# Latents of a paged cache: turned on TensorE after one load, or loaded a second time in blocks and turned on VectorE

## The chip, the cores and the metric

The kernel runs on one core of a Trainium2 chip. The metric is the device time of one launch in microseconds; the profile is one execution of the same program, with its own time beside it.

## What is computed

One inference step of a hybrid layer with two head groups: multi-head latent attention (8 heads of 64) and RWKV-7 (8 heads of 64). It serves 512 prompt rows and 8 sequences of 4 new rows, which attend to 4096 past positions each, kept in pages of 128 positions. A page holds latent rows of 256 numbers and rotary keys of 32. Keys and values of the past aren't stored; they come out of the latents, and the keys are normed per head:

```python
def _decompress(c_kv, w_ukv, g_kn):
    kv = jnp.einsum('btc,chd->bthd', c_kv, w_ukv)
    return _rmsnorm(kv[..., :NOPE], g_kn), kv[..., NOPE:]

def step(carry, phys):                                   # one page of each sequence
    c_blk = cache_ckv[layer, phys]
    kp_blk = cache_kpe[layer, phys]
    kn_blk, v_blk = _decompress(c_blk, w_ukv, g_kn)
    return _merge(carry, _attn_partial(qn, qp, kn_blk, kp_blk, v_blk, None)), None
```

Everything is in float32. The prompt's own attention is causal, in blocks of 128 rows. A projection of 1024 rows of weights stands in front, an output projection, a gate and an embedding behind.

## The kernel before, in words

The past is read as a stream of 64 steps of four pages each (`NSTEP`, `GT`), and a step has four slots. The instruction order of every engine is written out by hand. Each engine has a generator for the stream (`pages_sp`, `pages_pe`, `pages_act`, `pages_dve`), and the other stages call `on_pe.go(n)` and its like to place n slots of the stream between their own instructions (`Stream`, L156). So the stream runs beside five stages: the end of the preparation, the RWKV chunks of the prompt (68 slots), the sample sequences (23), the prompt's latents and queries (35), the prompt's attention (34), and then it runs alone for about 92 slots. What is left (output projection, gates) follows the stream.

In a step the stream does this:

- SyncE looks up four page numbers (`page_numbers`, L414), waits until a ring slot is free, and requests four pages of latents (L422, 32 partitions by 4 rows by 256 columns each) and four of rotary keys (L437). `on_sp` (L690) sets how far SyncE runs ahead; rings have four slots. SyncE takes its instructions strictly in order.
- TensorE turns the latents, so that their 256 columns lie on partitions: eight transposes of 128 x 128 in two runs (`turn_c`, L455). VectorE copies the first run out of PSUM (L618), ScalarE the second (L543), both into `c_T`.
- TensorE multiplies `c_T` by the key weights `wk`, a slot at a time (`norms`, L500); ScalarE squares (L554), VectorE sums the squares (L627). It also makes the scores (`dots`, L468 and L472; VectorE copies them, L622), turns scales and weights (L480, L484), and two steps later multiplies the weights by the latents in their first layout (`values`, L489).

At the start SyncE requests the four tiles of x, the sample and the state, then two chunks of the input weights (L718 to L725). TensorE turns the tiles (L1289) and projects them (L1304). ScalarE cuts `wk` out of `wukv` with a copy (L829). Between stages stands `recycle()`: it frees the stage's semaphores and holds all engines at a barrier (L1508, L1892, L2173, L2434). In the prompt's attention TensorE adds the causal mask with a second matmul by the identity (L2560), and VectorE then takes the row maximum (`top_of`, L2781).

```python
page = page_numbers(u)                                   # L429: four loads from SBUF
if u >= RING:
    sp.wait_ge(vv_ps, u - RING + 1)                      # the values that read this slot
    sp.sem_inc(slot_taken, 1)
if u >= ahead_pages:
    latent_pages(u, page)
```

Of the kernel before, what the change touches and what calls it, by code (L numbers as in the profile page):

```python
# [131 lines left out]
RING = 4  # L132
# [3 lines left out]
SEQ_SLOTS = 23  # L136
# [53 lines left out]
def build(nc, io):  # L190
    top = ExitStack()
    with top:
# [62 lines left out]
        r_ring = place("r_ring", [P, RING, GT * ROPE])  # L255
# [113 lines left out]
        ahead_pages = 3  # L369

        def w_due(n):
# [13 lines left out]
         pn_sh, pn_sb, pnt_ps, pnt_sb, av_ps, av_sb, wk_cut, tanh_done, z_ps, z_sb) = sems(*(  # L385
            "l_rms c_norm ct_ps ct_act ct_dve qkv_ps q_sb kv_sb q_sq k_sq h_sum h_rms q_n pe_n kr_done kh_done "
            "qt_ps qt_act qt_dve h_ref qg_sb wk_ps wk_sb qgt_ps qgt_sb qp_ps qp_sb qr_ps qr_sb sn_ps sn_sb snt_ps "
            "pn_sh pn_sb pnt_ps pnt_sb av_ps av_sb wk_cut tanh_done z_ps z_sb").split())
# [5 lines left out]
        def big(b):  # L394
# [10 lines left out]
        (ring_ready, slot_taken, k0_ps, k0_sb, k1_ps, k1_sb, tn_ps, tn_sb, rp_ps, rp_sb, no_ps, no_sb, red_sb,  # L405
         ri_sb, scale_sb, scale_ps, mul_sb, top_sb, al_sb, eq_sb, ew_ps, ew_sb, vv_ps, acc_sb, dve_a) = kept_sems(*(
            "ring_ready slot_taken k0_ps k0_sb k1_ps k1_sb tn_ps tn_sb rp_ps rp_sb no_ps no_sb red_sb "
            "ri_sb scale_sb scale_ps mul_sb top_sb al_sb eq_sb ew_ps ew_sb vv_ps acc_sb dve_a").split())
        c_in = kept_sems("c_in0", "c_in1", "c_in2", "c_in3")
# [15 lines left out]

        def pages_sp():
            sp = nc.sync
            for u in range(NSTEP):
# [6 lines left out]
                for x in range(GT):  # L435
                    p4 = slice(32 * x, 32 * x + 32)
                    sp.dma_start(r_ring[p4, u % RING, :],  # L437
                                 io["cache_kpe"][bass.ds(page[x], 1)].rearrange("o (p t) c -> (o p) (t c)", t=GT)
                                 ).then_inc(r_in[u % RING], 16)
                yield  # L440

        def pages_pe():
            pe = nc.tensor

            def turn_c(u, k):
                if k == 0:
                    pe.wait_ge(c_in[u % RING], 16 * GT * (u // RING + 1))
                    if u == 1:
                        pe.wait_ge(k1_sb, 1)
                    if u >= 2:  # L450
                        pe.wait_ge(rp_sb, u - 1)
                else:
                    pe.wait_ge(k0_sb, u + 1)
                for t in range(GT):
                    mm = pe.transpose(PS[:, TURN, t * P:(t + 1) * P], c_ring[:, u % RING, t, k * P:(k + 1) * P], ident)  # L455
                mm.then_inc((k0_ps, k1_ps)[k], 1)

            def turn_r(u):
                pe.wait_ge(r_in[u % RING], 16 * GT * (u // RING + 1))
                if u + 1 < NSTEP:  # L460
                    pe.wait_ge(k1_sb, u + 2)
                else:
                    pe.wait_ge(rp_sb, u)
                pe.transpose(PS[:, TURN, 0:P], r_ring[:, u % RING, :], ident).then_inc(tn_ps, 1)
# [21 lines left out]
            def values(u):  # L486
                pe.wait_ge(ew_sb, u + 1)
                for t in range(GT):
                    mm = pe.matmul(PS[t * QH:(t + 1) * QH, MISC, at_v], ew[:, t * QH:(t + 1) * QH],  # L489
                                   c_ring[:, u % RING, t, :], start=True, stop=True)  # L490
                mm.then_inc(vv_ps, 1)

            def norms(u, t):
                v = u * GT + t
                if t == 0:
                    pe.wait_ge(k1_sb, u + 1)
# [7 lines left out]
            pe.wait_ge(ring_ready, 1)  # L504
            turn_c(0, 0)
            turn_c(0, 1)
            for u, t in slots:
                ahead = u + 1 < NSTEP
                if t == 0:
                    if ahead:  # L510
                        turn_c(u + 1, 0)
                    if u >= 2:
                        turn_weights(u - 2)
                if t == 1:
                    if ahead:
                        turn_c(u + 1, 1)
                    if u >= 2:
                        values(u - 2)
# [19 lines left out]
        def pages_act():  # L538
            act = nc.scalar

            def turned_c(u):
                act.wait_ge(k1_ps, u + 1)
                nc.scalar.copy(c_T[:, u % 2, 1, :], PS[:, TURN, :]).then_inc(k1_sb, 1)  # L543

            def turned_r(u):
                act.wait_ge(tn_ps, u + 1)
                nc.scalar.copy(r_T[:], PS[:, TURN, 0:P]).then_inc(tn_sb, 1)

# [28 lines left out]
            turned_c(0)  # L577
            for u, t in slots:
                ahead = u + 1 < NSTEP
                if t == 0:  # L580
# [4 lines left out]
                    square(u, t)  # L585
                if t == 1:
                    if ahead:
                        turned_c(u + 1)
                    square(u, t)
                if t == 2:  # L590
                    turned_r(u)
                    square(u, t)
                if t == 3:
                    if u >= 1:
                        weights(u - 1)
                    square(u, t)
# [10 lines left out]
        def pages_dve():  # L607
# [12 lines left out]
            def dotted(u):  # L620
                dve.wait_ge(rp_ps, u + 1)
                dve.tensor_copy(dots_s[:].rearrange("p x c -> p (x c)"), PS[:, TURN, P:3 * P]).then_inc(rp_sb, 1)  # L622
# [39 lines left out]

            dve.memset(c_ring[:, :, :, KVL:KVL + 1], 1.0).then_inc(ring_ready, 1)  # L663
            turned_c(0)
            for u, t in slots:
# [10 lines left out]
                if t == 3:  # L676
                    dotted(u)
# [12 lines left out]
        on_sp = Stream(pages_sp(), lambda slot: min(NSTEP, max(RING, (slot - 2) // GT + RING - 1)))  # L690
# [23 lines left out]
        with nc.Block() as block:  # L714
            @block.sync
            def _(sp):
                for i in range(NT - 1):
                    sp.dma_start(xn[:, i, :], io["x_prompt"][i * P:(i + 1) * P, :]).then_inc(x_in[i], 16)  # L718
                sp.dma_start(xn[0:NS, NT - 1, :], io["x_sample"]).then_inc(x_in[NT - 1], 16)
                sp.dma_start(stx[:], io["state_shift"]).then_inc(x_in[NT], 16)  # L720
# [6 lines left out]

                weights(0)
                weights(1)
# [5 lines left out]
                for n in range(2, len(chunks)):  # L735
# [5 lines left out]
                    weights(n)  # L741
                    if n == 5:
# [8 lines left out]
                for u in range(ahead_pages):  # L751
                    latent_pages(u, page_numbers(u))
# [5 lines left out]
            def _(act):  # L758
# [32 lines left out]
                squares(0)  # L791
                squares(1)
                m0, mn = CONST["newmask"]
                act.dma_start(cst[:, NFIRST:NCONST], io["consts"][:, NFIRST:NCONST]).then_inc(table_in, 16)
                act.dma_start(cols[:], io["cols"]).then_inc(table_in, 16)
                turned(0)
                squares(2)
                turned(1)
# [4 lines left out]
                projected(0)  # L803
                turned(4)
                projected(2)
# [12 lines left out]
                def latent_roots():  # L818
# [6 lines left out]
                    act.wait_ge(w_lat, 48)  # L825
                    act.wait_ge(stored, shifts_out)
                    act.wait_ge(xT_ps, NT + 1)
                    nope = wukv[:].rearrange("p k (h c) -> p k h c", h=H)[:, :, :, 0:NOPE]
                    nc.scalar.copy(wk[:].rearrange("p k (h c) -> p k h c", h=H), nope).then_inc(wk_cut, 1)  # L829
# [71 lines left out]
                for p in range(RWC):  # L901
                    act.wait_ge(rw_ps, p + 1)
# [26 lines left out]
                    if p == 7:  # L929
                        key_roots(0)  # L930
                        act.wait_ge(pn_sh, 1)
# [2125 lines left out]
```

## Time and profile before

| | us |
|---|---|
| launches timed: median of 3 (lowest, highest) | 1370.22 (1369.78, 1373.98) |
| the profiled execution: its own time | 1373.91 |
| its span, first to last instruction | 1372.0 |
| TensorE busy in the span | 1301.0 |
| VectorE / ScalarE / GpSimd busy | 707.8 / 459.9 / 150.8 |
| granted TensorE clock, mean share of full | 0.973 |

The profiled execution's time is its span and 1.91 us around it. Instructions of a sequencer (waits, address arithmetic, DMA requests) don't count as busy in the profile; SyncE does nothing else, so it has no row among the busy engines, and its work is seen in the timeline and in the rows of its lines. Busy times of matmuls overlap, since they are pipelined: what a run of them takes is read from the start of one run to the start of the next.

### The profile page before, as it was taken

The numbers are of one execution on the slowest core, as the hardware profiler recorded it, in microseconds if no ns is written. First come the engines' busy times: TensorE is split into PE (matmuls) and PEld (weight loads), VectorE is DVE, ScalarE is ACT, GpSimd is POOL, SyncE is SP. The second block draws the span as 40 slices with busy tenths as digits, with TensorE's granted clock in tenths as the row PEclk, the third lists the DMA queues.
The fourth block names the chain that finished last, engine by engine and source line by source line (L and its number), as shares of the span: only waits on it lengthen the run. The fifth ranks groups of instructions, "written<-read, shape, count | busy, mean of one in ns | idle before, by whom it ended". The sixth has DMA issues, their size and how long they took to land. (4 is left out here: it accounts for less than half of the span.)

```text
span 1372.0 us, 26075 instructions
## 1 busy us (share of the span) xinstructions
PE 1301.0 (95%) x9543; PEld 750.1 (55%) x9543; DVE 707.8 (52%) x1749; ACT 459.9 (34%) x1108; POOL 150.8 (11%) x182
## 2 busy tenths in 40 slices
PE   5999999699999999999989999999999999989898
PEld 3545677556666666555445445666544444445343
DVE  3001436644665656555737876667666666520321
ACT  3001343233343433332434433434344444310220
POOL 0000314400020201114402230000000000000000
PEclk9999999789999999999999999999999999998999
DMA  5422121101111111131141113221334221101000
GB/s 206 155 74 54 32 62 32 52 19 37 37 37 37 37 37 37 37 71 36 40 129 41 40 39 113 97 90 43 86 112 116 68 69 53 49 0 35 16 16 35
DMA packets 82995, 81.49 MB, mean 59 GB/s; under 512 B 18946, under 2 KB 76611, under 8 KB 82868
## 3 DMA queue, kind: packets, MB, share of 16 engines
q1 hardware_dynamic: 80452, 73.87, 18.1%
q10 hardware_dynamic: 2416, 5.96, 1.2%
q8 instruction: 76, 1.25, 0.4%
q14 instruction: 51, 0.42, 0.1%
HBM read 75.72 MB, written 4.07 MB: 58 GB/s over the span
## 5 line engine op out<-in xcount | busy, mean ns | idle before, releaser
L500 PE MATMUL PS<-wk,c_T 128*128 128x512 f32 x1024 | 500.8, 612 | 0.0
L627 DVE TENSOR_REDUCE ssq<-sq__69 128x8 f32<-128x512 f32 x256 | 175.4, 685 | 221.1 <-ACT sq__69 L554 218.7
L500 PEld LDWEIGHTS PS<-wk,c_T 128*128 128x128 f32 x1024 | 176.3, 192 | 163.0 <-issue 145.7
L554 ACT ACTIVATE sq__69<-PS 128x512 f32<-128x512 f32 x256 | 152.8, 597 | 320.5 <-PE PS L500 320.2
L455 PE MATMUL PS<-cst,c_ring 128*128 128x128 f32 x512 | 83.0, 287 | 24.7 <-DVE c_ring L663 10.1
L1470 PE MATMUL PS<-xnT,w_ring 128*128 128x276 f32 x416 | 104.7, 409 | 0.0
L455 PEld LDWEIGHTS PS<-cst,c_ring 128*128 128x128 f32 x512 | 60.4, 147 | 69.7 <-issue 45.0
L1304 PE MATMUL PS<-w_ring,xnT 128*128 128x424 f32 x256 | 95.3, 530 | 2.1 <-DMA w_ring<-in_w_in 2.1
L1470 PEld LDWEIGHTS PS<-xnT,w_ring 128*128 128x128 f32 x416 | 79.9, 195 | 21.9 <-issue 4.1
L1304 PEld LDWEIGHTS PS<-w_ring,xnT 128*128 128x128 f32 x256 | 48.5, 193 | 46.8 <-issue 44.3
L2655 PE MATMUL PS<-w_g,nT 128*128 128x512 f32 x128 | 56.0, 594 | 0.0
L618 DVE COPY c_T<-PS 128x512 f32<-128x512 f32 x64 | 43.7, 683 | 16.8 <-PE PS L455 16.6
L977 DVE COPY nat<-PS 128x424 f32<-128x424 f32 x8 | 4.8, 598 | 78.1 <-PE PS L1304 78.1
L543 ACT COPY c_T<-PS 128x512 f32<-128x512 f32 x64 | 37.3, 582 | 23.1 <-PE PS L455 23.0
L489 PE MATMUL PS<-c_ring,ew 128*32 128x257 f32 x512 | 41.2, 393 | 0.2 <-ACT ew L575 0.2
L472 PE MATMUL PS<-c_T,qp 128*32 128x128 f32 x1024 | 41.2, 279 | 0.0
L2655 PEld LDWEIGHTS PS<-w_g,nT 128*128 128x128 f32 x128 | 24.1, 190 | 30.9 <-issue 30.9
L2931 ACT ACTIVATE pr<-PS,mx 128x128 f32<-128x128 f32 (+3 forms) x32 | 16.9, 527 | 64.2 <-DVE mx L2781 64.2
L1251 POOL TENSOR_TENSOR diff<-cur 128x512 f32<-128x512 f32 x13 | 17.4, 1338 | 187.0 <-DVE cur_s L1155 176.1
L660 DVE SCALAR_TENSOR_TENSOR acc<-acc,ms,PS 128x257 f32<-128x257 f32 x64 | 30.4, 474 | 12.8 <-PE PS L489 12.8
L2847 DVE TENSOR_TENSOR yo<-PS,sgate 128x1024 f32<-128x1024 f32 (+1 forms) x5 | 5.1, 1012 | 59.5 <-ACT sgate L2963 41.0
L1151 DVE COPY cur<-PS 128x236 f32<-128x236 f32 x13 | 5.2, 400 | 58.8 <-PE PS L1470 51.7
(534 smaller groups left out, 1873.3 us busy)
## 6 DMA issues: line engine op xcount, KB each, us to landing
c_ring<-in_cache_ckv SPq DMA_DIRECT2D x256, 128.0 KB, 2.8
w_ring<-in_w_in SPq DMA_DIRECT2D x4, 1696.0 KB, 14.4
w_ring<-in_w_in SPq DMA_DIRECT2D x9, 512.0 KB, 5.0
r_ring<-in_cache_kpe SPq DMA_DIRECT2D x256, 16.0 KB, 1.8
w_o<-in_w_out SPq DMA_DIRECT2D x8, 512.0 KB, 3.7
w_g<-in_w_ple_gate SPq DMA_DIRECT2D x8, 512.0 KB, 3.6
xn<-in_x_prompt SPq DMA_DIRECT2D x4, 512.0 KB, 7.0
w_ring<-in_w_in SPq DMA_DIRECT2D x2, 1024.0 KB, 5.8
```

What stands on the lines that cost most here:

```text
L455: mm = pe.transpose(PS[:, TURN, t * P:(t + 1) * P], c_ring[:, u % RING, t, k * P:(k + 1) * P], ident)
L472: mm = pe.matmul(PS[t * QH:(t + 1) * QH, TURN, 2 * P:3 * P], qp[:, k, u // STEPS, :], c_T[:, u % 2, k, t * P:(t + 1) * P], start=(k == 0), ...
L489: mm = pe.matmul(PS[t * QH:(t + 1) * QH, MISC, at_v], ew[:, t * QH:(t + 1) * QH], c_ring[:, u % RING, t, :], start=True, stop=True)
L500: mm = pe.matmul(PS[:, NORM[v % 2], :], c_T[:, u % 2, k, t * P:(t + 1) * P], wk[:, k], start=(k == 0), stop=(k == 1))
L543: nc.scalar.copy(c_T[:, u % 2, 1, :], PS[:, TURN, :]).then_inc(k1_sb, 1)
L554: nc.scalar.activation(sq_[:, v % 2, :], PS[:, NORM[v % 2], :], ACT.Square).then_inc(no_sb, 1)
L618: dve.tensor_copy(c_T[:, u % 2, 0, :], PS[:, TURN, :]).then_inc(k0_sb, 1)
L627: dve.tensor_reduce(ssq[:, u % 2, t * H:(t + 1) * H], sq_[:, v % 2, :].rearrange("p (h c) -> p h c", h=H), AX.X, ALU.add).then_inc(red_sb, 1)
L660: dve.scalar_tensor_tensor(out=acc[:, b, :], in0=acc[:, b, :], scalar=ms[:, 3:4], in1=PS[:, MISC, at_v], op0=ALU.mult, op1=ALU.add).then_i ...
L1304: mm = pe.matmul(PS[:, u % 4, 0:w], xnT[:, k, i * P:(i + 1) * P], w_ring[:, c % 2, k, 0:w], start=(k == 0), stop=(k == KD - 1))
L1470: mm = pe.matmul(PS[:, 2 * (p % 2) + part, 0:t1 - t0], w_ring[:, wc % 2, k, at_:at_ + P], xnT[:, k, t0:t1], start=(k == 0), stop=(k == KD ...
L2655: mm = pe.matmul(PS[:, g_bank(i) + half, :], nT[:, i % 2, k, :], w_g[:, k, half * 512:(half + 1) * 512], start=(k == 0), stop=(k == KD - 1))
```

## The change

The latents of a step are requested twice. As before they come as four pages into `c_ring`, for the values. Besides, they come as sixteen blocks into the new `c_blocks`: for each page and each quarter of the 256 columns one request of 32 partitions by 4 rows by 64 columns, placed so that a turn of every 32 x 32 block on VectorE gives `c_T` (its partitions hold the latent's columns in another order, and `wk` is loaded in that order, by eight small requests in place of ScalarE's cut). The turns on TensorE and the copies out of PSUM go; the copy of the scores moves from VectorE to ScalarE. Rings of latents and blocks have two slots, that of rotary keys four.

```diff
-RING = 4
+RING = 2
+R_RING = 4
+        c_blocks = place("c_blocks", [P, RING, GT, GT, KVL // 4])
-        ahead_pages = 3
+        blocks_ahead, pages_ahead = 2, 1
+        def latent_blocks(u, page):
+            for x in range(GT):
+                rows_x = io["cache_ckv"][bass.ds(page[x], 1)].rearrange("o (p t) c -> (o p) t c", t=GT)
+                for g in range(4):
+                    nc.sync.dma_start(c_blocks[32 * g:32 * g + 32, u % RING, :, x, :],
+                                      rows_x[:, :, g * (KVL // 4):(g + 1) * (KVL // 4)]).then_inc(b_in[u % RING], 16)
         def pages_sp():
...
             for u in range(NSTEP):
-                page = page_numbers(u)
                 if u >= RING:
+                    page = page_numbers(u)
                     sp.wait_ge(vv_ps, u - RING + 1)
                     sp.sem_inc(slot_taken, 1)
-                if u >= ahead_pages:
                     latent_pages(u, page)
...
+                v = u + RING + 1
+                if v < NSTEP:
+                    page = page_numbers(v)
+                    sp.wait_ge(ct_sb, v - RING + 1)
+                    sp.sem_inc(slot_taken, 1)
+                    latent_blocks(v, page)
+                    if v >= R_RING:
+                        sp.wait_ge(tn_ps, v - R_RING + 1)
+                    rope_pages(v, page)
                 yield
 # TensorE
-            def turn_c(u, k):
...
-                for t in range(GT):
-                    mm = pe.transpose(PS[:, TURN, t * P:(t + 1) * P], c_ring[:, u % RING, t, k * P:(k + 1) * P], ident)
-                mm.then_inc((k0_ps, k1_ps)[k], 1)
 # VectorE
             def turned_c(u):
-                dve.wait_ge(k0_ps, u + 1)
-                dve.tensor_copy(c_T[:, u % 2, 0, :], PS[:, TURN, :]).then_inc(k0_sb, 1)
+                dve.wait_ge(b_in[u % RING], 16 * GT * 4 * (u // RING + 1))
+                if u >= 2:
+                    dve.wait_ge(rp_ps, u - 1)
+                    dve.wait_ge(no_ps, (u - 1) * GT)
+                parts_c = c_blocks[:, u % RING].rearrange("p t x (k c) -> p k (t x) c", k=2)
+                dve.transpose(c_T[:, u % 2, 0, :].rearrange("p (b q) -> p b q", q=32), parts_c[:, 0])
+                dve.transpose(c_T[:, u % 2, 1, :].rearrange("p (b q) -> p b q", q=32), parts_c[:, 1]).then_inc(ct_sb, 1)
-        on_sp = Stream(pages_sp(), lambda slot: min(NSTEP, max(RING, (slot - 2) // GT + RING - 1)))
+        on_sp = Stream(pages_sp(), lambda slot: min(NSTEP + 1, slot // GT + 1))
 # the front, SyncE
-                for i in range(NT - 1):
-                    sp.dma_start(xn[:, i, :], io["x_prompt"][i * P:(i + 1) * P, :]).then_inc(x_in[i], 16)
...
+                tile_in(0)
                 weights(0)
+                for i in range(1, NT - 1):
+                    tile_in(i)
 # the prompt's attention: TensorE, then VectorE
-                    pe.matmul(bank(u % 2)[:, 0:w], qT[:, h, i * P:(i + 1) * P], k_T[:, h, 0:w], start=True, stop=False)
-                    pe.matmul(bank(u % 2)[:, w - P:w], ident, con("causal"), start=False, stop=True).then_inc(sc_ps, 1)
+                    pe.matmul(bank(u % 2)[:, 0:w], qT[:, h, i * P:(i + 1) * P], k_T[:, h, 0:w], start=True, stop=True
+                              ).then_inc(sc_ps, 1)
+                    V(dve.tensor_tensor(bank(u % 2)[:, w - P:w], bank(u % 2)[:, w - P:w], con("causal"), ALU.add))
```

The chunks, the sequences and the prompt's latents become one block of functions called one after the other, without the two barriers between them (L1892, L2173); a few waits take their place. Before the stream, pieces of the preparation (key norms, decays, new scores) move up by about one round in the order of TensorE, VectorE, ScalarE and GpSimd.

SyncE, one step of the stream where it runs alone, before. `pages` holds the page numbers; the request of `w_g` belongs to the last stage.

```order
L2525 DMA w_g<-in_w_ple_gate 128x1024
L416 TENSOR_LOAD pages
L416 ISA x2
...
L422 ISA [waits vv_ps]
L422 DMA c_ring<-in_cache_ckv 32x4x256
...
L437 ISA
L437 DMA r_ring<-in_cache_kpe 32x128
```

The same step of SyncE in the change:

```order
L2573 DMA w_g<-in_w_ple_gate 128x1024
L419 TENSOR_LOAD pages
L419 ISA x2
...
L425 ISA [waits vv_ps]
L425 DMA c_ring<-in_cache_ckv 32x4x256
...
L433 ISA [waits ct_sb]
L433 DMA c_blocks<-in_cache_ckv 32x4x64
...
L439 ISA [waits tn_ps]
L439 DMA r_ring<-in_cache_kpe 32x128
```

Where lines are left out, the pairs stand as often as there are requests: four lookups, four of latents and four of rotary keys before; now four lookups, four of latents, four more lookups, sixteen of blocks and four of rotary keys. In the whole program SyncE has 516 lookups where it had 268, and 1024 requests of blocks that weren't there.

TensorE, the first two slots of a step before (L500 are the norms, L484 and L489 weights and values):

```order
L455 MATMUL PS<-cst,c_ring 128x128 [waits rp_sb,c_in0]
L455 MATMUL PS<-cst,c_ring 128x128 x3
L484 MATMUL PS<-cst,ew_q 128x128 [waits eq_sb]
L500 MATMUL PS<-wk,c_T 128x512 [waits no_sb,k1_sb]
L500 MATMUL PS<-wk,c_T 128x512
L455 MATMUL PS<-cst,c_ring 128x128 [waits k0_sb]
L455 MATMUL PS<-cst,c_ring 128x128 x3
L489 MATMUL PS<-c_ring,ew 32x257 [waits ew_sb]
L489 MATMUL PS<-c_ring,ew 32x257 x3
L500 MATMUL PS<-wk,c_T 128x512 [waits no_sb]
```

The same two slots in the change:

```order
L498 MATMUL PS<-cst,ew_q 128x128 [waits eq_sb]
L517 MATMUL PS<-wk,c_T 128x512 [waits no_sb,ct_sb]
L517 MATMUL PS<-wk,c_T 128x512
L506 MATMUL PS<-c_ring,ew 32x257 [waits ew_sb,c_in0]
L506 MATMUL PS<-c_ring,ew 32x257 x3
L517 MATMUL PS<-wk,c_T 128x512 [waits no_sb]
```

The turns are gone; the norms wait for VectorE's turn (`ct_sb`), and the values now wait for the pages (`c_in`).

## Rows read from the trace of the kernel before

**Rows 1.** The page: busy time, share of the span, instructions of each engine.

```profile
PE 1301.0 (95%) x9543; PEld 750.1 (55%) x9543; DVE 707.8 (52%) x1749; ACT 459.9 (34%) x1108; POOL 150.8 (11%) x182
```

**Rows 2.** By stage: stretch, length; PE, PEld, DVE, ACT, POOL busy; clock, DMA share, GB/s.

```profile
262.00:582.00 320.00, 303.85 (x4486) 194.65 (x4486) 183.41 (x425) 115.96 (x259) 36.75 (x34) 0.97 0.12 34
833.00:966.00 133.00, 132.71 (x821) 86.64 (x822) 89.38 (x267) 52.47 (x157) 0.00 (x0) 1.00 0.27 84
966.00:1191.00 225.00, 225.00 (x1208) 110.77 (x1207) 139.84 (x390) 95.71 (x250) 0.00 (x0) 1.00 0.27 80
```

**Rows 3.** Timeline of TensorE in a bare step: start, length (us), what.

```profile
1004.30 0.60 PE L455 MATMUL PS<-cst,c_ring 128*128 128x128 f32 x4
1004.74 0.27 PE L484 MATMUL PS<-cst,ew_q 128*128 128x128 f32 x1
...
1006.57 0.62 PE L455 MATMUL PS<-cst,c_ring 128*128 128x128 f32 x4
1007.12 0.64 PE L489 MATMUL PS<-c_ring,ew 128*32 128x257 f32 x8
...
1189.07 1.93 PE PS L500 x4
```

**Rows 4.** Groups by line: busy, mean ns of one, idle time before and its end.

```profile
L455 PE MATMUL PS<-cst,c_ring 128*128 128x128 f32 x512 | 83.0, 287 | 24.7 <-DVE c_ring L663 10.1 <-PEq L207 5.8 <-DVE dots_s L622 4.2
L618 DVE COPY c_T<-PS 128x512 f32<-128x512 f32 x64 | 43.7, 683 | 16.8 <-PE PS L455 16.6
L2560 PE MATMUL PS<-cst 128*128 128x128 f32 x64 | 12.3, 273 | 0.0
```

**Rows 5.** Timeline of SyncE's queue in two bare steps.

```profile
1008.03 2.88 SPq L422 DMA_DIRECT2D c_ring<-in_cache_ckv  x4
1011.09 1.94 SPq L437 DMA_DIRECT2D r_ring<-in_cache_kpe  x4
1013.08 0.42 SPq L2525 DMA_DIRECT2D w_g<-in_w_ple_gate  x1
1017.88 2.84 SPq L422 DMA_DIRECT2D c_ring<-in_cache_ckv  x4
```

**Rows 6.** SyncE by line: ns (least/median/most), first and last start.

```profile
L422 SPq DMA_DIRECT2D c_ring<-in_cache_ckv x256: 563/572/1386, 241.3 to 1168.2; - x128
...
L437 SPq DMA_DIRECT2D r_ring<-in_cache_kpe x256: 315/316/1716, 261.9 to 1170.5; - x128
...
L416 SPq TENSOR_LOAD <-pages x268: 260/266/507, 238.7 to 1163.9; - x134
```

**Rows 7.** SyncE's first rope requests in the timeline; its longest wait.

```profile
261.92 10.32 SPq L437 DMA_DIRECT2D r_ring<-in_cache_kpe  x12
...
278.06 1.93 SPq L437 DMA_DIRECT2D r_ring<-in_cache_kpe  x4
...
SPq L432 <- PE PS L489: 330.7, 57, 15.7
```

**Rows 8.** SyncE's other requests by line: ns (least/median/most).

```profile
L290 SPq DMA_DIRECT2D out_wkv_sample<-s_nat x8: 595/650/685, 676.0 to 690.5; - x8
...
L725 SPq DMA_DIRECT2D w_ring<-in_w_in x15: 367/406/3094, 3.7 to 217.3; - x15
...
L2525 SPq DMA_DIRECT2D w_g<-in_w_ple_gate x8: 416/416/423, 974.0 to 1043.3; - x8
```

**Rows 9.** DMA: SyncE's queue (packets, MB, share of 16 engines); issue to landing.

```profile
q1 hardware_dynamic: 80452, 73.87, 18.1%
...
c_ring<-in_cache_ckv SPq DMA_DIRECT2D x256, 128.0 KB, 2.8
```

**Rows 10.** Busy time by stretch, where TensorE pauses (columns as in rows 2).

```profile
0.00:18.00 18.00, 3.92 (x17) 3.22 (x17) 6.98 (x17) 8.37 (x18) 0.20 (x4) 1.00 0.92 317
255.00:276.00 21.00, 9.33 (x38) 6.49 (x38) 15.55 (x21) 2.81 (x5) 12.35 (x8) 0.66 0.10 28
686.00:700.00 14.00, 8.23 (x42) 4.12 (x42) 3.51 (x9) 5.12 (x18) 0.00 (x0) 0.76 0.59 185
```

More of the change, by code:

```diff
@@ L502, in norms @@
                 mm.then_inc(no_ps, 1)
-            pe.wait_ge(ring_ready, 1)
-            turn_c(0, 0)
-            turn_c(0, 1)
+            yield
+            yield
             for u, t in slots:
[L508 to L518, printed above, removed]
+                if t == 0 and u >= 2:
+                    turn_weights(u - 2)
+                if t == 1 and u >= 2:
+                    values(u - 2)
                 if t == 2:
@@ L791, in _ @@
                 squares(0)
+                turned(0)
                 squares(1)
+                squares(2)
+                turned(1)
                 m0, mn = CONST["newmask"]
@@ L984, in _ @@
                 normed(0)
+                turned(0)
                 normed(1)
-                turned(0)
                 normed(2)
@@ new lines, in chunk_pe @@
+                mm.then_inc(l_ps, 1)
+                for h in range(H):
+                    for ck in HALVES:
+                        mm = pe.matmul(eight(2, ck)[:, at_head(h), :], gram[ck, at_head(h), 2, :],
+                                       vn[ck, i, h * HN:(h + 1) * HN], start=True, stop=True)
+                mm.then_inc(w_ps, 1)
+                on_pe.go(2)
+                pe.wait_ge(low_sb, 3 * i + 1)
+                products(0, gram[:, :, 0], low[:, 0])
+                products(1, low[:, 0], gram[:, :, 0]).then_inc(y2_ps, 1)
@@ new lines, in chunk_pe @@
+                on_pe.go(1)
+                pe.wait_ge(u5_sb, i + 1)
+                pe.wait_ge(low_sb, 3 * i + 3)
+                turns(3, ua)
+                products(0, low[:, 2], ua).then_inc(t5_ps, 1)
+                on_pe.go(1)
+                pe.wait_ge(t5_sb, i + 1)
+                products(1, pa[:, 0], pa[:, 1]).then_inc(u6_ps, 1)
+                on_pe.go(1)
+                pe.wait_ge(u6_sb, i + 1)
+                for o in range(H):
+                    for ck in HALVES:
+                        mm = pe.matmul(bank(2 + o // 4)[ck, (o % 4) * P:(o % 4 + 1) * P], ub[ck, o, :], aw[ck, o, :, :],
+                                       start=True, stop=True)
@@ new lines, in chunk_pe @@
+                mm.then_inc(rt_ps, 1)
+                for h in range(H):
+                    o, j, hs = at_head(h), h // 2, slice(h * HN, (h + 1) * HN)
+                    for c, ck in enumerate(HALVES):
+                        dst = bank(2 + c)[hp(h), j * HN:(j + 1) * HN]
+                        pe.matmul(dst, bk[ck, 1, hs], vn[ck, i, hs], start=True, stop=False)
+                        mm = pe.matmul(dst, bk[ck, 0, hs], nw[ck, o, 1, :], start=False, stop=True)
+                mm.then_inc(h_ps, 1)
@@ new lines, in chunk_pe @@
+                on_pe.go(1)
+                pe.wait_ge(rt_sb, i + 1)
+                pe.wait_ge(s_clear, 1)
+                for h in range(H):
+                    mm = pe.matmul(bank(0)[hp(h), h // 2 * HN:(h // 2 + 1) * HN], gt[hp(h), 0, h // 2, :],
+                                   st[hp(h), 2 * i % 3, h // 2, :], start=True, stop=True)
+                mm.then_inc(s_ps, 1)
+                pe.wait_ge(hc_sb, i + 1)
+                for h in range(H):
+                    o, j, hs = at_head(h), h // 2, slice(h * HN, (h + 1) * HN)
+                    for ck in HALVES:
+                        dst = eight(2, ck)[:, o, :]
+                        pe.matmul(dst, gram[ck, o, 1, :], nw[ck, o, 1, :], start=True, stop=False)
+                        mm = pe.matmul(dst, gram[ck, o, 3, :], vn[ck, i, hs], start=False, stop=True)
```

1646 lines of the change are left out of this document (813 added, 833 removed).

## The prediction

> **What bounds the kernel now.** I read the page first: TensorE is busy for 1301.0 of 1372.0 us, no other engine for more than 52% [rows 1], and the DMA engines are lightly loaded (18.1% [rows 9]). The chain of work that ended last is a string of the same matmuls, from the streaming of the cached pages to the end. So the kernel is bound by TensorE, and a change that takes work from TensorE should help, unless something else takes its place. The second view is the table by stages [rows 2]: from 262 to 1191 us the 64 steps of the stream are spread over four stages, and TensorE is busy in nearly all of each. The third is TensorE's timeline of one bare step [rows 3]: eight transposes of latents in two runs of four. The first run takes its place from 1004.30 to 1004.74 us, the second from 1006.57 to 1007.12, together 0.99 us of a step; the group's 83.0 us of busy time counts overlapped pipeline time too, and its 24.7 us of idle time is the wait for what it needs [rows 4].
>
> The fourth view is the one most readers would leave out, because SyncE counts as no work: what SyncE's own queue does [rows 5]. In the bare stretch SyncE issues a step's requests at 1008.03 and the next step's at 1017.88, so a step is 9.85 us. Four requests for latents take from 1008.03 to 1011.09, which is 3.06 us or 0.765 each; the four for rotary keys take 1.99 us to the next request, 0.50 each. A request is a serial instruction: 572 ns for the DMA itself [rows 6], and 0.19 us for working out its address and the gaps. Before them come four lookups of page numbers, each a load (266 ns [rows 6]) and a check. Twelve rope requests with two groups of lookups between them take 10.32 us, four alone 1.93, so four lookups cost (10.32 - 1.93)/2 - 1.99 = 2.2 us [rows 7]. Together SyncE works 2.2 + 3.06 + 1.99 = 7.25 us of the 9.85, and waits the rest for TensorE (330.7 us in all) [rows 7]. It already has only 2.6 us to spare per bare step.
>
> **The change, part by part.** *SyncE.* For each step the change adds sixteen requests and a second group of four lookups; nothing of the old is removed. Their cost isn't in the trace, since no request of four rows by 64 columns on 32 partitions is there. Bounds from rows: the cheapest request with a looked-up address is the rope's, 0.50 us; the cheapest with two free dimensions (w_ring, 367 ns) would come to 0.56 with the same 0.19 us of address work and gaps; the dearest like it, the stores of 8 x 64 columns on 64 partitions (650 ns median, 685 at most), would come to 0.84 and 0.88 [rows 6, 8]. I take 0.765, the latents' own: the same 32 partitions, the same four pieces on each, the same looked-up address, and only the pieces are shorter. A step then asks of SyncE 2 x 2.2 + 3.06 + 16 x 0.765 + 1.99 = **21.7 us**. Before, a step took 18.8 us in the first stage (320 us for 17 steps), 15.6 in the fourth (133 us for 8.5) [rows 2] and 9.85 alone. So SyncE becomes the bound in every stage of the stream.
>
> The sum up to the request for the last step's blocks: 1024 x 0.765 = 783, 61 groups of latents x 3.06 = 187, 63 of ropes x 1.99 = 125, 126 groups of lookups x 2.2 = 277, 39 other requests x 0.47 = 18 (w_g's 416 ns and a gap) [rows 8]: 1390 us. It starts where the first lookup stands now, 238.7 us [rows 6], less about 5 for the front: 234. That gives 1624; the landing takes 2.8 us [rows 9], two turns on VectorE about 1.4 (nearest row: a copy of the same size, 0.68 each [rows 4]), and then the end of step 62 and step 63 remain on TensorE, 2 x (9.85 - 0.99) = 17.7. The last norms end at 1646. From there to the end it is 181 us now (1191.0 [rows 3] to 1372.0), which the change leaves alone: 1827. Around the span lay 1.91 us: 1829, so **1830 us** against the profiled execution's 1373.91. That execution lies 0.27% above the median of the runs shown, 1370.22; a difference of 0.3% is about the least that can be told from none.
>
> Does SyncE wait as well? Before the blocks of step v it now waits until step v-2's are turned, and before latents of step u until step u-2's values are done; ropes, later latents and stores stand behind. With SyncE late, VectorE has long turned what lies two requests back, so I count nothing. The other way round, VectorE's turn of step u+1 stands ahead of step u's reductions; when it waits for blocks, ScalarE's squares and TensorE's norms of step u stop behind it. That is how a late request stops everything.
>
> *DMA engines.* A step brings 2048 pieces of 256 bytes more. At the mean of all packets now, 18.1% x 16 x 1372 us over 80452 packets = 49 ns [rows 9], that is 6.3 us on each of 16 engines, beside 21.7 of issue: hidden, and if SyncE were cheap it would still fit in 8.9.
>
> *TensorE, VectorE, ScalarE.* 512 transposes go (64 x 0.99 = 63 us, and up to 24.7 of waits), and 64 causal matmuls (up to 64 x 0.273 = 17 us if none overlaps; about 7 taken [rows 4]); two stage boundaries go (5.8 us of pause in the 14 around 692 [rows 10], as much taken for the other). All of it lies inside the stream, where TensorE would now wait for SyncE: worth nothing. The cover for VectorE's added turns and mask is the same wait; without it, VectorE has 225.0 - 139.8 us free in the bare stage [rows 2], and two turns in place of one copy, with the copy of the scores gone to ScalarE, add less than 0.7 us a step.
>
> *The front.* TensorE is busy 3.9 of the first 18 us [rows 10]; with the first weights asked for behind one tile instead of four, I take about 5 us (0 to 10) off the remaining 14. This part is before the stream and stays. The eight small loads in place of ScalarE's cut, and the new order before the stream, I cost at nothing: they lie beside the projections' matmuls, and if that cover failed it would shift the start by a few us.
>
> **The rivals.** *Faster (the other side): issue costs little, TensorE's saving shows.* What speaks for it is TensorE's 95%. It would give 1374 - 63 - about 12 of the waits - 7 - 12 - 5 = **1275 us**. Its price is the block request: to reach even 1374 the 99 us must be eaten in the 22.8 bare steps (225 us by 9.85), T = 8.86 + 4.34 = 13.2 us, and a request then takes (13.2 - 4.4 - 3.06 - 1.99)/16 = 0.23 us, of which 0.19 is address work and gaps. The DMA itself would have to take 0.04 us, against 0.316 for the shortest with a looked-up address [rows 6]. Chance 3%. The Trainium skill (DMA: Bandwidth & Descriptors, Issuing engines are not separate DMA queues) says that the time the sequencer takes to initiate a DMA is usually small relative to the DMA itself. By that rule this rival would win and the time be 1275; the trace disagrees here: 0.765 us of issue for each latent request, one behind the other, 7.25 of SyncE's 9.85 us already.
>
> *Cheaper requests:* the wait is on SyncE as above, but a block costs 0.50 to 0.68 us because its pieces are small: 1024 x 0.265 less at the cheap end, **1560**; 1620 at 0.56. For it: time isn't in proportion to pieces (w_ring's 1024 pieces take 367 ns). Against: the requests with two free dimensions on fewer than 128 partitions take 572 to 685 ns [rows 6, 8]. Chance 22%.
>
> *Dearer requests or a cold TensorE:* at 0.84 it is 1830 + 1024 x 0.075 = **1907**. And where TensorE pauses its granted clock falls: 0.66 in the stretch with 9.33 of 21 us busy, 0.76 with 8.23 of 14 [rows 10], between its levels of 2.4 and 1.2 GHz. A bare step would still fit (8.9/0.66 = 13.4 us in 21.7), but a step of the first two stages, about 17.8 us of work, would not below 0.82; at 0.75 these 22.75 steps lose 2 us each, 46 us: 1876, with dear requests 1953. Chance 14%.
>
> **How the numbers follow.** SyncE as the bound at 0.68 to 0.84 us a block has 60%: 1745 to 1907, likeliest 1830. Cheaper 22%, dearer or cold 14%, faster 3%, and 1% that it comes out even. The range takes the bounds of the price: 1560 to 1950, and leaves out the fast rival and the far end of the cold one. Faster by over 0.3%: 0.03; within: 0.01; slower: 0.96.
>
> **What would show it.** SyncE's requests back to back from 234 us on, one block DMA at about 572 ns; its wait for values (330.7 us) nearly gone; steps 21.7 us apart in every stage, the bare one too; VectorE idle until blocks land; TensorE idle over a third of the span with a lower clock; the part after the last norms still 181 us. The prediction is wrong if the block request takes well under 0.5 us, if steps of the bare stage stay under 10 us, or if SyncE waits in the stream.

## The result, and the profile after

The changed kernel takes 1891.64 us (median of four runs, 1891.15 to 1894.12) against 1372.1 us of the kernel before in the same comparison: a ratio of 1.3789, 95% interval 1.3755 to 1.3823. That is 520 us slower. The prediction was 1830 us: the sign and the cause are right, the size is 62 us short, 3.3%. The profiled execution took 1894.12 us, its span is 1892.3.

The page's busy line, and two of its lines in forty slices (tenths of busy time of TensorE, and TensorE's granted clock), after the change:

```profile
PE 1350.3 (71%) x8967; PEld 737.9 (39%) x8967; DVE 716.6 (38%) x1781; ACT 439.0 (23%) x1107; POOL 151.3 (8%) x182
...
PE   7999963987777777937774687755544445559999
...
PEclk9999986998888986978886798877777777779999
```

By the page's count TensorE runs 576 matmuls fewer than before [rows 1], and it is busy for less of a span that has become longer: 71% where it was 95%. No other engine is near its limit either. A page on which every engine is idle for over a quarter of the time asks for the queue that the page doesn't count.

SyncE's queue in the bare stretch, where the stream runs alone (start, duration from the first request of a group to its last, line, request, count), to be laid beside [rows 5]:

```profile
1606.60 2.86 SPq L425 DMA_DIRECT2D c_ring<-in_cache_ckv  x4
1611.93 12.19 SPq L433 DMA_DIRECT2D c_blocks<-in_cache_ckv  x16
1624.31 1.94 SPq L439 DMA_DIRECT2D r_ring<-in_cache_kpe  x4
1628.74 3.53 SPq L425 DMA_DIRECT2D c_ring<-in_cache_ckv  x4
1634.72 11.82 SPq L433 DMA_DIRECT2D c_blocks<-in_cache_ckv  x16
1646.73 2.26 SPq L439 DMA_DIRECT2D r_ring<-in_cache_kpe  x4
```

From one group of latents to the next it is 1628.74 - 1606.60 = 22.1 us, where it was 9.85. More than half of it is the sixteen block requests; between the groups stand lookups, and no gap in which SyncE waits. What one request costs, by source line (least/median/most ns, first and last start):

```profile
L433 SPq DMA_DIRECT2D c_blocks<-in_cache_ckv x1024: 563/564/1687, 237.9 to 1690.2; - x171
...
L425 SPq DMA_DIRECT2D c_ring<-in_cache_ckv x256: 563/572/1857, 250.8 to 1709.3; - x128
...
L439 SPq DMA_DIRECT2D r_ring<-in_cache_kpe x256: 315/316/1528, 270.0 to 1692.5; - x128
...
L419 SPq TENSOR_LOAD <-pages x516: 260/266/775, 235.3 to 1706.2; - x172
```

A block of 64 columns costs the queue as much as a latent page of 256: 564 ns against 572. Who waits for it, from the groups of instructions (busy us, mean ns of one, then the idle time before them and what ended it):

```profile
L628 DVE STREAM_TRANSPOSE c_T<-c_blocks 128x512 f32<-128x512 f32 x64 | 45.4, 709 | 448.3 <-DMA c_blocks<-in_cache_ckv 448.3
...
L494 PE MATMUL PS<-cst,rep 128*128 128x128 f32 x64 | 25.2, 393 | 332.0 <-DVE acc L667 332.0
```

In all, VectorE stands for 448.3 us before the first of a step's two turns, waiting for blocks to land. TensorE's largest wait, 332.0 us, is put down to VectorE's `acc` (L667), which I read as a wait of the second hand: `merge`, which writes `acc`, stands behind the turn in VectorE's order, so it is late when the blocks are late. The table by stretches (length, busy us and count of TensorE, its weight loads, VectorE, ScalarE, GpSimd, then granted clock, DMA share, GB/s):

```profile
335.00:790.00 455.00, 366.29 (x4768) 220.59 (x4768) 200.91 (x487) 127.08 (x299) 56.24 (x54) 0.86 0.21 53
790.00:1060.00 270.00, 159.04 (x711) 80.66 (x708) 112.71 (x292) 69.30 (x201) 35.69 (x64) 0.78 0.24 63
...
1330.00:1711.00 381.00, 196.86 (x791) 85.96 (x792) 112.08 (x303) 66.94 (x191) 0.00 (x0) 0.73 0.24 62
1711.00:1892.00 181.00, 167.25 (x548) 78.43 (x546) 43.51 (x79) 28.60 (x53) 0.00 (x0) 0.94 0.07 26
```

In the bare stretch (the third line) TensorE is busy for 52% and its granted clock falls to 0.73. The part behind the last norms, 181 us, is what it was. And the DMA engines' share is little higher than before (18.1% [rows 9]), with nearly three times the packets. In time, the share by the span, that is 403 us for each engine instead of 248:

```profile
q1 hardware_dynamic: 230084, 108.02, 21.3%
...
c_blocks<-in_cache_ckv SPq DMA_DIRECT2D x1024, 32.0 KB, 2.1
```

### The profile page after: what moved, and what is told of

Read it like the earlier page. It is cut to its first block and busy times, and to the rows that moved or that the text cites. A ratio compares the mean times of both kernels' runs of the same rounds, so it can differ in the third digit from the quotient of the medians.

```text
span 1892.3 us, 28916 instructions
## 1 busy us (share of the span) xinstructions
PE 1350.3 (71%) x8967; PEld 737.9 (39%) x8967; DVE 716.6 (38%) x1781; ACT 439.0 (23%) x1107; POOL 151.3 (8%) x182
## 3 DMA queue, kind: packets, MB, share of 16 engines
q1 hardware_dynamic: 230084, 108.02, 21.3%
## 5 line engine op out<-in xcount | busy, mean ns | idle before, releaser
L517 PE MATMUL PS<-wk,c_T 128*128 128x512 f32 x1024 | 576.4, 693 | 2.0 <-DVE c_T L629 2.0
L517 PEld LDWEIGHTS PS<-wk,c_T 128*128 128x128 f32 x1024 | 204.9, 222 | 205.0 <-issue 199.8
L494 PE MATMUL PS<-cst,rep 128*128 128x128 f32 x64 | 25.2, 393 | 332.0 <-DVE acc L667 332.0
L628 DVE STREAM_TRANSPOSE c_T<-c_blocks 128x512 f32<-128x512 f32 x64 | 45.4, 709 | 448.3 <-DMA c_blocks<-in_cache_ckv 448.3
L494 PEld LDWEIGHTS PS<-cst,rep 128*128 128x128 f32 x64 | 11.3, 177 | 350.0 <-issue 349.8
L486 PE MATMUL PS<-c_T,qp 128*32 128x128 f32 x1024 | 47.4, 311 | 0.0
L2607 PE MATMUL PS<-k_Tp,qTp 96*128 96x128 f32 (+3 forms) x64 | 24.1, 459 | 32.6 <-PEq L208 32.6
L629 DVE STREAM_TRANSPOSE c_T<-c_blocks 128x512 f32<-128x512 f32 x64 | 42.8, 669 | 0.0
L482 PEld LDWEIGHTS PS<-r_T,q_rope 128*128 128x128 f32 x128 | 28.7, 244 | 32.2 <-issue 31.0
L2615 PE MATMUL PS<-cst,pr 128*128 128x128 f32 x80 | 15.9, 298 | 26.4 <-ACT pr L2980 25.5
L1839 POOL TENSOR_TENSOR low<-raw_l,cst 128x512 f32<-128x512 f32 x12 | 12.7, 1090 | 253.5 <-ACT raw_l L1794 253.5
```

Of the source, the lines that this page charges most:

```text
L486: mm = pe.matmul(PS[t * QH:(t + 1) * QH, TURN, 2 * P:3 * P], qp[:, k, u // STEPS, :], c_T[:, u % 2, k, t * P:(t + 1) * P], start=(k == 0), ...
L494: pe.transpose(PS[:, MISC, at_t], rep[:], ident).then_inc(scale_ps, 1)
L517: mm = pe.matmul(PS[:, NORM[v % 2], :], c_T[:, u % 2, k, t * P:(t + 1) * P], wk[:, k], start=(k == 0), stop=(k == 1))
L628: dve.transpose(c_T[:, u % 2, 0, :].rearrange("p (b q) -> p b q", q=32), parts_c[:, 0])
L629: dve.transpose(c_T[:, u % 2, 1, :].rearrange("p (b q) -> p b q", q=32), parts_c[:, 1]).then_inc(ct_sb, 1)
```

## The experiments

**Theory:** the end is set by the sum of what SyncE issues, request by request. **Rivals:** the small pieces on the DMA engines; VectorE's turns and their waits; a part of the change outside the stream. A piece is a run of adjacent bytes that a request moves, 64 columns or 256 bytes in a block; a request of one block has 128 of them. Three of the first four runs leave the bytes and the turns alone and change only what SyncE does.

### Four block requests instead of sixteen, same bytes and pieces

```diff
-                for g in range(4):
-                    nc.sync.dma_start(c_blocks[32 * g:32 * g + 32, u % RING, :, x, :],
-                                      rows_x[:, :, g * (KVL // 4):(g + 1) * (KVL // 4)])...
+                nc.sync.dma_start(c_blocks[:, u % RING, :, x, :],
+                                  rows_x.rearrange("p t (g c) -> g (p t) c", g=4))...
...
```

> The sixteen block requests of a step become four (one for each page, all four column quarters in one request of 512 pieces of 256 bytes); bytes, pieces, layout and turns stay. Theory (SyncE's requests are the bound; it spent 793 us on 1024 block requests, 0.774 us each): if a request costs the same whatever it holds, 256 x 0.77 = 198 us, so 595 us less on SyncE, its sum falls to 861 us and TensorE is the bound again: 1250 to 1350 us. If a request's price grows with its pieces (rope: 32 pieces, 315 ns; blocks: 128 pieces, 564 ns; so 232 + 2.6 a piece, 1.56 + 0.21 us for 512): 256 x 1.77 = 453 us, SyncE's sum 1116 us, end near 1550 us. Rival 1 (the DMA engines' small pieces bound the step) and rival 2 (VectorE's turns or their wait bound it): nothing changes, 1890 us.

Measured: 1580.01 us (1576.95 to 1583.37), 1.1497 times before (1.1469 to 1.1524). That is 312 us faster than the change with the same 2048 pieces of 256 bytes in a step and the same turns, so the first two rivals fall. SyncE's queue in the bare stretch:

```profile
1330.13 3.45 SPq L425 DMA_DIRECT2D c_ring<-in_cache_ckv  x4
1336.05 5.68 SPq L432 DMA_DIRECT2D c_blocks<-in_cache_ckv  x4
1341.92 3.08 SPq L438 DMA_DIRECT2D r_ring<-in_cache_kpe  x4
```

The blocks of a step now take some 5.8 us of the queue, not 12.2. A request with four times the pieces costs about twice as much: 381.9 us for 256 of them, 1.49 us each. A flat price would have given 1250 to 1350 us, a price by pieces 1550. The blocks came out cheaper than that second price (453 us), but the rope requests behind them have become dearer, 3.08 us for four instead of 1.94, and 212.7 us in the whole stream instead of 138.5. The section on the hardware says what is known of it.

### Half of the blocks

```diff
-                for g in range(4):
+                for g in range(4 if u < RING else 2):
...
```

> From the third step on only two of the four column quarters are requested (8 block requests a step instead of 16; the rest of the blocks keeps older columns, so half of the turned latents is left out). Theory: 62 x 8 x 0.774 = 384 us less on SyncE, 1505 us, steps of 16.2 us where the stream runs alone. Rival VectorE's turns: 1890 us. A rival of pieces on the DMA engines would fall too, so this run only tells whether the fall is one of 0.77 us for each request.

Measured: 1526.67 us (one run), 365 us less than the change; 1505 was expected. SyncE's 528 block requests took 411.6 us, 0.780 each, so the price of one stayed. The blocks' time fell by 381 us; 14 of that came back in the rest of the queue, most of it in the ropes (149.9 us for 138.5).

### One group of lookups in a step

```diff
-                    page = page_numbers(u)
+                    page = kept.pop(u)
                     sp.wait_ge(vv_ps, u - RING + 1)
...
-                    page = page_numbers(v)
+                    page = kept[v] = page_numbers(v)
```

> Only the second lookup group of a step goes: SyncE keeps the four page numbers of the blocks in registers and uses them three steps later for the latents. No byte, piece, request or turn changes. Theory: 61 groups of 2.25 us less, 137 us: 1755 us. Rivals of bytes, pieces or VectorE: 1890 us.

Measured: 1735.37 us (one run), 156 us less; 137 were expected, and the rivals expected nothing. The time of the lookups on SyncE fell by 137.0 us (289.8 to 152.8), as expected; the latents' requests became cheaper as well, 169.7 us for 196.8. No byte, no request and no turn was touched. The bare stretch shows steps of 19.5 us:

```profile
1459.20 2.55 SPq L425 DMA_DIRECT2D c_ring<-in_cache_ckv  x4
1464.62 11.82 SPq L433 DMA_DIRECT2D c_blocks<-in_cache_ckv  x16
1476.62 1.95 SPq L439 DMA_DIRECT2D r_ring<-in_cache_kpe  x4
1478.75 2.55 SPq L425 DMA_DIRECT2D c_ring<-in_cache_ckv  x4
```

### Four block requests and one group of lookups

> Both edits: four block requests of 512 pieces and one lookup group in a step. Theory with a price by pieces: 1550 - 137 = about 1415 us while SyncE is the bound; with a flat price TensorE is the bound in both and it changes little against the merged one: 1250 to 1350 us. Rivals: 1890 us.

Measured: 1473.33 us (1468.96 to 1475.5), ratio 1.0717 (1.0688 to 1.0745). That is 58 us more than the 1415 expected from a price by pieces, and still slower than before. Beside the other stages SyncE now keeps up (steps of 15.4 us beside the prompt's attention, as in the runs without blocks below), but a bare step takes some 15.3 us as well, where TensorE needed 9.85.

### Sixteen requests of a quarter of the size

```diff
+                rows = GT if u < RING else 1
                 for g in range(4):
-                    nc.sync.dma_start(c_blocks[32 * g:32 * g + 32, u % RING, :, x, :],
+                    nc.sync.dma_start(c_blocks[32 * g:32 * g + 32, u % RING, 0:rows, x, :],
...
```

> All sixteen block requests of a step stay, but from the third step on each brings one row instead of four (32 pieces instead of 128, a quarter of the bytes; the other rows of the blocks keep older latents, so three quarters of the turned latents are left out). Theory (a price of its own for each request, and one for each piece): as the rope, 32 pieces, 315 ns and about 0.2 of address work and gaps, 0.52 us instead of 0.774: 62 x 16 x 0.25 = 250 us less, 1640 us. If the price is flat per request: 1890 us. If it goes by pieces alone (a quarter): 62 x 16 x 0.42 us less, 1470 us or lower.

Measured: 1644.27 us (one run). The request by source line:

```profile
L434 SPq DMA_DIRECT2D c_blocks<-in_cache_ckv x1024: 315/316/1674, 237.0 to 1440.8; - x171
```

So 32 pieces cost 316 ns, like the rope's 32, and 128 pieces 564. With the address work a request came to 551.7/1024 = 0.539 us. Neither a flat price (1890 us) nor one by pieces alone (1470) fits; a price for the request and one for each piece does (1640); the cheap end of the prediction's range of prices was real, but for a request of 32 pieces.

The change and these five runs, side by side. SyncE's sum is the time from its first lookup to the end of its last block request, with its waits in it:

| | SyncE's sum, us | its end | span | span less end |
|---|---|---|---|---|
| the change | 1455.5 | 1690.7 | 1892.3 | 201.6 |
| one lookup group | 1300.1 | 1534.7 | 1733.6 | 198.9 |
| small requests | 1206.7 | 1441.1 | 1642.5 | 201.4 |
| merged | 1140.9 | 1375.9 | 1577.4 | 201.5 |
| half | 1088.3 | 1323.5 | 1524.9 | 201.4 |
| merged, one lookup group | 1030.4 | 1265.6 | 1470.0 | 204.4 |

Over 422 us of span the last column stays within 6: the time of all six is SyncE's sum and a constant. That the sum is work and not waiting is read from its waits: 7 to 12 us in the first four kernels and 19 in the half, but 40 in the last, 26 of them for values that still read a ring slot. So the first five are bound by SyncE nearly throughout, and the last only in part: steps 2 to 18, counted from 0, beside the chunks, take 268.8 us there, as long as in both runs without blocks, so TensorE and not SyncE sets their pace.

### What the change would bring if the second requests cost nothing

```diff
-                    latent_blocks(v, page)
...
```

> No block is requested after the first two steps; VectorE goes on turning what lies there, so the latents of all later steps are left out of the scores. Everything else of the change stays: turns on VectorE, ropes, latents, both lookup groups. Theory: SyncE has 22.6 - 12.4 = about 10 us of work in a step, less than TensorE's 15, so TensorE is the bound and the run shows what the change would bring if the second requests cost nothing: 1275 us by the prediction's first rival, between 1260 and 1310 us. Rival (VectorE's turns, 1.4 us a step and their waits, hold TensorE): above 1370 us.

Measured: 1343.94 us (one run). That is between the two expectations: faster than before, but 69 us above the 1275 of the prediction's rival. The 32 block requests of the first two steps are still in it.

> As the run without blocks after the second step (the latents of later steps are left out of the scores), and the second lookup group goes too. In the run without blocks the bare steps were 9.3 us, and SyncE's work there is 2 x 2.25 lookups + 2.9 latents + 1.9 ropes = 9.3 us as well. Theory (SyncE still holds the bare steps there): they fall to TensorE's own pace, 8.9 us by the prediction's 9.85 - 0.99 or a little less; 22 steps by 0.4 to 0.7, so 9 to 15 us: about 1330 us. Rival (9.3 us is already TensorE's and VectorE's pace): 1342 to 1345 us.

Measured: 1335.0 us (one run), 9 us less, near the theory's number, but only in part by its mechanism: the bare steps gave 5 of them, and they didn't fall below 9.3 us. Without the second lookups nearly all were 9.3; with them the later ones were 9.4 to 10.2, so SyncE had been just at the edge. What keeps TensorE at 9.3 instead of 8.86 is mostly seen in its timeline of a bare step of this run (start, duration, line, count, idle time before and its releaser):

```profile
1042.76 1.98 PE L516 MATMUL PS<-wk,c_T 128*128 128x512 f32 x4
1044.58 0.27 PE L477 MATMUL PS<-cst,r_ring 128*128 128x128 f32 x1
1045.03 0.30 PE L493 MATMUL PS<-cst,rep 128*128 128x128 f32 x1 [0.18 <-DVE acc L667]
1045.17 1.88 PE L516 MATMUL PS<-wk,c_T 128*128 128x512 f32 x4
```

The same two turns in a bare step before:

```profile
1048.93 0.27 PE L464 MATMUL PS<-cst,r_ring 128*128 128x128 f32 x1
1049.04 0.27 PE L480 MATMUL PS<-cst,rep 128*128 128x128 f32 x1
```

From the turn of the ropes (L477) to the turn of the scales (L493) it is 0.45 us, where the two followed each other in 0.11 before: 0.34 of the 0.47 us that the step is above 8.86. The scales wait for `acc`, and `acc` stands on VectorE behind two turns of 0.70 and 0.67 us, where one copy of 0.68 stood.

### The rest of the change with the stream of before

The stream's generators, rings and lookups of before, put into the changed kernel; front order, two barriers fewer, preparation moved up, the causal mask on VectorE and `wk` by requests stay (two straight requests, since the order of columns is the old one). This tests the third rival.

> The stream of before (latents requested once, turned on TensorE, copied by VectorE and ScalarE, rings of four) inside the other parts of the change (front order, two barriers fewer, preparation moved up, causal mask on VectorE, key weights by requests). Theory that the loss is the stream's alone: this is faster than before, 1340 to 1365 us (front 3.4 us, two barriers, 32 mask matmuls). Rival (a part outside the stream costs as well): above 1372 us.

Measured: 1349.05 us (1346.93 to 1355.23), against 1372.42 of before on the same chip: ratio 0.9830 (0.9808 to 0.9853). It is faster than both kernels by the interval, though by less than 2% against before, and it is the fastest of the runs that compute everything. Its page, and its norms by source line (least/median/most ns, first and last start):

```profile
PE 1289.4 (96%) x9479; PEld 738.6 (55%) x9479; DVE 716.0 (53%) x1781; ACT 459.5 (34%) x1107; POOL 151.8 (11%) x182
...
L500 PE MATMUL PS<-wk,c_T x1024: 592/592/1222, 261.1 to 1165.5; 128*128 128x512 f32 x171
```

The first norms start at 261.1 us instead of 274.3 (13 us from the front and the preparation); from the first to the last it is 904.4 us instead of 916.1 (12 from the barriers and the mask); behind the last it is 181.6 in both.

> The stream of before inside the other parts, with the causal mask back on TensorE as a second matmul. The steps beside the prompt's attention were 16.1 us before and 15.5 with the mask on VectorE. Theory: 8.5 steps by 0.6 us, 5 us more: 1354 us. The prediction put 7 us on it (up to 17): 1356 us, up to 1366. If the mask is hidden anyway: 1349 us.

Measured: 1355.76 us (1354.22 to 1356.99), ratio 0.9860 (0.9839 to 0.9882). The two intervals overlap, so the total alone doesn't settle the mask. The steps do: beside the prompt's attention the norms of one step start 16.1 us after those of the step before, as in the kernel before, and 15.5 us with the mask on VectorE.

### Latents requested by ScalarE

```diff
                 square(u, t)
+                if t == 1 and u >= RING:
+                    page = page_numbers(u, nc.scalar)
+                    act.wait_ge(vv_ps, u - RING + 1)
+                    act.sem_inc(slot_taken, 1)
+                    latent_pages(u, page, nc.scalar)
...
```

> Merged block requests (four of 512 pieces), and the latents of a step are looked up and requested by ScalarE, behind its second square. SyncE keeps lookups 2.3, blocks 6.0 and ropes 3.3, 11.6 us a step, below TensorE's 15; ScalarE gets 2.3 + 3.1 = 5.4 us a step more (its busy time is 439 us of 1372). Theory: SyncE is no longer the bound and the time falls to near that of the run without blocks, 1280 to 1340 us, below before. Rival (the requests bind wherever they are issued, by the DMA engines' pieces): as the merged one, 1580 us; ScalarE held up by its requests and holding TensorE: 1340 to 1450 us.

Measured: 1573.53 us (1570.38 to 1578.01), ratio 1.1457 (1.1427 to 1.1488), where 1280 to 1340 us was expected. It is hardly better than the merged one and close to the 1580 of the rival of pieces, but not for that rival's reason: the run with four block requests and one group of lookups has the same pieces and takes 1473 us. SyncE now waits for VectorE's turns, 191.8 us in all:

```profile
SPq L458 <- DVE c_T L629: 191.8, 45, 14.5
```

ScalarE's and TensorE's timelines of one bare step:

```profile
1106.97 0.60 ACT L559 ACTIVATE sq__69<-PS 128x512 f32<-128x512 f32 x1 [1.89 <-PE PS L511]
1109.35 2.82 ACTq L425 DMA_DIRECT2D c_ring<-in_cache_ckv  x4
1112.21 0.27 ACT L546 COPY r_T<-PS 128x128 f32<-128x128 f32 x1 [4.64 <-issue]
...
1112.53 0.49 PE L476 MATMUL PS<-r_T,q_rope 128*128 128x128 f32 x2 [3.72 <-ACT r_T L546]
```

ScalarE looks up and issues for 4.6 us before it copies the turned ropes, and TensorE stands for 3.7 of them. Beside the chunks most steps became 17 to 21 us (13 to 18 in the merged run); that ScalarE's copies hold up the chunks' own work there is my reading, not shown by a run of its own. The cost of issuing went along to the engine that issues. I had counted ScalarE's busy share and not its place in the chain.

## Why the prediction was right, and where it was short

**SyncE as the bound: shown.** It doesn't rest on the trace alone: taking 62 lookup groups away, which nobody waits for by name, took 156 us off. SyncE's wait for values, 330.7 us before [rows 7], is gone; what is left of it after the change (us in all, times, longest):

```profile
SPq L458 <- PE PS L506: 3.3, 1, 3.3
```

**The steps.** 21.7 us was said; by the starts of the norms 25 steps from 1146 to 1703 us take 22.3 each. "In every stage" holds on the mean only. Single steps take 51 us (280 to 331, and 810 to 861) and 57 us (1002 to 1059), and TensorE then catches up in steps of 12 to 18. What it mostly waits for there is not the blocks. The waits of 809 to 865, and then of 1000 to 1062 (engine, line, releaser, us in total, times, longest):

```profile
PE PS L2251 <- DMA wukv<-in_w_ukv: 29.3, 1, 29.3
...
PE PS L2607 <- PEq L208: 32.6, 1, 32.6
```

The first is the prompt's latents, whose weights SyncE requests behind two steps of the stream; the second is the barrier before the prompt's attention, which SyncE reaches last: its rope requests go out until 1056.1 us and the barrier opens at 1057.8. In the first long step it is a barrier too, 34.6 us of TensorE's time. A loaded queue holds up everything that shares it. In SyncE's sum that cost little, since SyncE went on issuing meanwhile.

**The 62 us** are terms of SyncE's sum that were a little too small, each one by price and not by count (measured: every instruction up to the start of the next on SyncE, short waits included):

| | predicted, us | measured |
|---|---|---|
| 1024 block requests | 783 | 792.7 |
| 126 groups of lookups | 277 | 289.8 |
| 61 groups of latents | 187 | 196.8 |
| 63 groups of ropes | 125 | 138.5 |
| 39 other requests | 18 | 25.8 |
| semaphore events, drains and branches on SyncE | not counted | 11.9 |
| sum | 1390 | 1455.5 |

The choice of 0.765 us for a block, by its likeness to the latents, was right to 1%: 0.774. So it is chance that the 1907 of the rival of dear requests lies nearer to the result: its 0.84 us for a block didn't come. The prices had been read where the stream runs alone and SyncE has pauses. In a queue without pauses the tails count: the block's median is 564 ns, its mean 581; the first rope behind the blocks has a median of 445 ns and not 316. Semaphore instructions of SyncE were left out of the sum. Start (235.3 for 234) and tail held: the last norms end at 1711.9 and it is 180.4 us from there.

**The rule against.** The Trainium skill (DMA: Bandwidth & Descriptors, Issuing engines are not separate DMA queues) calls the sequencer's time to initiate a DMA usually small relative to the DMA. Here a block takes 2.1 us from issue to landing and 0.774 us of the sequencer, and landings overlap while issue doesn't; the measurement decides. By the rule the time would have been the fast rival's.

**The fast rival's time was wrong.** 1275 us took the whole of TensorE's 0.99 us a step, and waits besides, for saved. With nearly free requests the runs came to 1344 and 1335. Laid beside the stream of before in the same surroundings (1349 us), the 1335 divide by the starts of the norms like this: the first two steps take 49.0 us instead of 30.2, the next seventeen, beside the chunks, 268.8 instead of 287.4, the next twenty-two 363.4 instead of 360.9, and the last twenty-three, the bare ones, 214.7 instead of 226.5. So the saving came whole beside the chunks (1.1 us a step) and by half in the bare steps. There two turns on VectorE delay `merge`, and the turn of the scales waits for it. In the first two steps TensorE waits 11.5 us for rotary keys, whose requests stand behind the 32 block requests that the run keeps, and 10.2 us at a barrier. Why the twenty-two between gain nothing stays open. The sentence that VectorE's added work was less than 0.7 us a step and had cover failed in this: in a bare step VectorE had the time, but not at that place of its order.

**The parts outside the stream** were put at 5 (front), 12 (barriers) and 7 us (mask), 24 together, and hidden; with the stream of before they bring 23.4. The sum was right, the shares weren't: about 13, 7 and 5, by the trace, where they add up to 25. Of the 13, SyncE's first lookup accounts for 3.4 (235.3 for 238.7 [rows 6]); the rest comes from the preparation moved up, which the prediction had costed at nothing. The two weren't run apart.

**The DMA engines** hid the added pieces, as said: 21.3% of their time, and four requests of the same pieces were 312 us faster. Their cost had been put too high: 6.3 us of each engine in a step, where 403 less 248 us over 64 steps is 2.4.

**TensorE's clock** fell as the rival of a cold TensorE described (0.73 in the bare stretch), but no term needs it: SyncE's one wait for TensorE's values is 3.3 us long, and the span less SyncE's end is the same in runs with a mean clock of 0.837 and of 0.913.

## What to carry to other kernels

Before adding transfers to a queue, add up everything that its engine issues in a step, lookups and semaphores too, and compare that with the step; the profile's busy table doesn't show it, the queue's own timeline does. When work is taken from the bounding engine, ask at which place in the next engine's order its replacement stands: VectorE had time to spare in a bare step, but the matmul that waited behind its two turns gained nothing by that. A change of several parts that loses may hold parts that win: with the old stream the rest was 1.7% faster than before.

## What the runs showed of the hardware

The median time of a request on SyncE rises with its pieces on the same 32 partitions, 316 ns for 32 and 564 ns for 128, but not in proportion. Requests of 512 pieces on 128 partitions (the merged run) show a second effect: by their place in the group of four the medians are 651, 1077, 1672 and 1675 ns, and the first rope behind them takes 1580 ns instead of 316. So the first one goes out cheaply and the later ones cost up to some 1.7 us. That they wait for those before them is the nearest reading; no run tried it. The number of pieces isn't the whole price either, since w_ring's requests go out in 367 to 406 ns [rows 8]. What sets the difference between 651 ns and those wasn't tried.
